# A two-block transformer on one core: a ninth weight slot, a reordered start, later router loads, and twelve modulation units moved to the end of the second mixture

**Profiler page.** How to read it: one execution, slowest core, us unless ns; L and a number is a source line. 1 busy time by engine, 2 the same in 40 slices (tenths; PEclk the granted TensorE clock), 3 DMA queues, 4 the chain that set the end, 5 groups by cost and what they waited for, 6 DMA issues and landing times. The chain is left out here.

```text
span 2653.7 us, 43423 instructions
## 1 busy us (share of the span) xinstructions
PE 2169.2 (82%) x18238; PEld 1522.3 (57%) x18238; DVE 1247.2 (47%) x1974; ACT 775.6 (29%) x1303; POOL 213.7 (8%) x207
## 2 busy tenths in 40 slices
PE   5999999896874899887767766899998887768765
PEld 3977776894442789543334334677777644334333
DVE  3367676544223444543333336666545643234334
ACT  4266666321112423211111114444423311011112
POOL 2001000001101000000000002111111100000001
PEclk8999999996997999899989887999999999889988
DMA  9167776628997323899999992211113699999995
GB/s 355 42 208 240 228 237 208 73 90 351 371 419 296 102 96 119 307 389 390 419 414 411 415 391 73 72 49 42 49 42 128 226 377 407 408 411 417 414 413 224
DMA packets 211850, 684.69 MB, mean 258 GB/s; under 512 B 23021, under 2 KB 122038, under 8 KB 152502
## 3 DMA queue, kind: packets, MB, share of 16 engines
q1 hardware_dynamic: 198742, 646.01, 64.4%
q0 software_dynamic: 8912, 21.04, 2.3%
q10 hardware_dynamic: 3984, 14.68, 1.4%
HBM read 671.68 MB, written 21.00 MB: 261 GB/s over the span
## 5 line engine op out<-in xcount | busy, mean ns | idle before, releaser
L220 PE MATMUL PS<-second 128*128 128x256 f32 (+1 forms) x4944 | 932.3, 346 | 56.5 <-DVE second L250 21.8
L220 PE MATMUL PS<-ring,arena 128*32 128x256 f32 (+5 forms) x7520 | 680.2, 459 | 280.8 <-DMA ring<-in_moe_w_down 120.5
L220 PEld LDWEIGHTS PS<-second 128*128 128x128 f32 x4944 | 762.3, 193 | 202.0 <-issue 32.5
L220 PEld LDWEIGHTS PS<-ring,arena 128*32 128x32 f32 (+2 forms) x7520 | 339.6, 125 | 570.2 <-issue 393.7
L220 PE MATMUL PS<-arena 128*128 128x128 f32 (+9 forms) x1872 | 320.4, 357 | 28.5 <-DVE arena L239 11.3
L232 ACT ACTIVATE arena<-PS 128x512 f32<-128x512 f32 (+1 forms) x217 | 106.1, 489 | 599.5 <-PE PS L220 498.6
L220 PEld LDWEIGHTS PS<-arena 128*128 128x128 f32 (+4 forms) x1872 | 180.2, 162 | 147.0 <-issue 100.9
L239 DVE TENSOR_TENSOR arena<-PS,arena 128x512 f32<-128x512 f32 (+1 forms) x305 | 210.6, 690 | 110.2 <-PE PS L220 83.5
L232 ACT ACTIVATE arena<-arena 128x128 f32<-128x128 f32 (+4 forms) x299 | 176.1, 589 | 201.3 <-DVE arena L239 70.5
L239 DVE TENSOR_TENSOR arena<-arena,PS 128x256 f32<-128x256 f32 (+1 forms) x77 | 41.0, 532 | 407.3 <-PE PS L220 406.1
L239 DVE TENSOR_TENSOR second<-ring,second 128x1024 fp32r<-128x1024 f32 (+1 forms) x90 | 149.0, 1656 | 159.0 <-ACT second L232 153.2
(11 more groups left out here) (160 smaller groups left out, 1221.5 us busy)
## 6 DMA issues: line engine op xcount, KB each, us to landing
ring<-in_moe_w_down SPq DMA_DIRECT2D x152, 1024.0 KB, 11.4
ring<-in_moe_w_up SPq DMA_DIRECT2D x150, 1024.0 KB, 11.4
ring<-in_moe_w_gate SPq DMA_DIRECT2D x142, 1024.0 KB, 12.1
ring<-in_ada_w SPq DMA_DIRECT2D x48, 1024.0 KB, 5.4
ring<-in_w_mod SPq DMA_DIRECT2D x22, 1024.0 KB, 7.4
ring<-in_gdn_in_w SPq DMA_DIRECT2D x32, 512.0 KB, 4.1
ring<-in_hg_w_in SPq DMA_DIRECT2D x24, 512.0 KB, 6.8
arena<-in_moe_w_gate SPq DMA_DIRECT2D x12, 1024.0 KB, 8.4
```

The costliest lines, as they stand in the source:

```text
L220: return P.e.matmul(o, l, r, start=st, stop=sp)
```

**Timings so far.**

- time, median of 3: 2655.65 us (2650.84 to 2662.92)
- the profiled execution: 2655.89 us, span 2653.7 us
- TensorE (PE) busy: 2169.2 us (82%)
- VectorE (DVE) busy: 1247.2 us (47%)
- ScalarE (ACT) busy: 775.6 us (29%)
- mean granted TensorE clock: 0.923
- read from HBM: 671.68 MB, 261 GB/s over the span

**Computes.**

```python
def first_block(...):                      # HGRN2 mixer, then 16 experts, top 2
    mod = silu(c) @ w_mod + b_mod          # 1024 x 6144: shift, scale, gate, twice
    mod_c = silu(c_ctx) @ w_mod + b_mod
    x = x + g1 * hgrn2_mixer(modulate(x, ...), modulate(ctx, ...))
    x = x + g2 * moe_ffn(modulate(x, norm2_g, sh2, sc2))
    return rms_norm(x, final_g)

def second_block(x, ...):
    cs = silu(c_2)
    for i in range(2):
        mod = cs @ ada_w[i] + ada_b[i]     # 1024 x 6144 for each layer
        sh1, sc1, gt1, sh2, sc2, gt2 = split(mod, 6)
        h = rmsnorm(x, norm_w[i, 0]) * (1 + sc1) + sh1
        y = short_conv_mixer(h) if i == 0 else gated_deltanet_mixer(h)
        x = x + gt1 * rmsnorm(y, norm_w[i, 1])
        h = rmsnorm(x, norm_w[i, 2]) * (1 + sc2) + sh2
        y = hier_moe(h)                    # 64 experts, top 2 in one group, and a shared one
        x = x + gt2 * rmsnorm(y, norm_w[i, 3])
    return x
```

**Change tried.** The diff does four things. A ninth ring slot ("spare", 8 KB a partition) takes part in the three mixtures; the scratch space for software DMA descriptors is set to 8192 bytes. The start waits with the first value weight until modulation unit 6 has landed, and units 10 and 11 are multiplied in the middle of the first value product. The router weights of the next mixture are loaded after the last expert's weights and no longer in the fifth group of experts. Units 60 to 71 are no longer in the mixer's passes: the remaining units are laid out two or four to a pass, with each group's turning matmuls in the next pass, and the twelve are loaded behind the second mixture's last expert, multiplied ahead of the delta mixer's first transposes, and turned while its gates are computed. What depends on them is computed there.

```diff
+    spare = sb("spare", [128, 2048])
-        a = ring[:, s * 2048:s * 2048 + n] if s < RINGN else view(EXTRA[s], n)
+        a = ring[:, s * 2048:s * 2048 + n] if s < RINGN else spare[:, 0:n] if s == SPARE else view(EXTRA[s], n)
...
+    LATE = 15
+    crep_late = view(28928, 8, 32)
+    mrows_late = [view(29952 + 256 * i, 256) for i in range(3)]
...
     def mod_pe(n):
-        which = MODS[n // 24][1]
         w, g, r = unit("mod", n, k=2), n // 4, n % 4
-        b = PS[:, 3, 0:256]
-        P.wait_ge(at("ld", "mod", n), at("crep"), at("ev", "mod", g - 1) if r == 0 and g else None)
+        late = g >= LATE
+        rep_ = crep_late if late else crep[MODS[n // 24][1]]
+        if late:
+            b = take(state["late"], "modb", g, done=("ev", "mod", g)) if r == 0 else bank("modb", g)
+        else:
+            b = PS[:, 3, :]
+            P.wait_ge(at("ev", "mod", g - 1) if r == 0 and g else None)
+        P.wait_ge(at("ld", "mod", n), at("crep late") if late else at("crep"))
         for k in range(2):
             for j in range(4):
...
+        S.wait_ge(at("ld", "mod", 6))
         load2(slots(1), cols_of(w_in, F), "v", 0)
+        S.wait_ge(at("ld", "mod", 7))
...
-        for n in range(8, 12):
+        for n in range(8, 10):
             mod_pe(n)
...
                 for half in range(2):
+                    if half:
+                        mod_pe(10)
+                        mod_pe(11)
                     for k in range(8):
...
     MODS_OF = [[] for _ in range(16)]
-    for n in range(13, 72):
-        MODS_OF[(n - 13) // 4].append(n)
+    MODS_OF[0] = [15]
+    for it, n in enumerate((4, 2, 2, 4, 4, 4, 2, 2, 4, 4, 4, 2, 2, 4)):
+        MODS_OF[it + 1] = [MODS_OF[it][-1] + 1 + j for j in range(n)]
+    ENDS = [ms[-1] // 4 if ms and ms[-1] % 4 == 3 else None for ms in MODS_OF]
...
+            elif it and ENDS[it - 1]:
+                mod_turn_pe(ENDS[it - 1], state["body"])
             mods_pe(ms[0:1])
...
-            if n == 4 and m.i < 2:
-                router_sp(MO[m.i + 1])
         count = count_of(m, S)
         moe_load(m, turn, m.NP - 1, (2,))
+        if m.i < 2:
+            router_sp(MO[m.i + 1])
...
         elif m.shared:
+            for n in range(4 * LATE, 72):
+                mod_sp(n, turn)
             S.wait_ge(at("ps", "cm", m.i, m.NB - 1, 3, 1))
...
+            if m.i == 1:
+                G.wait_ge(at("ps", "cm", m.i, m.NB - 1, 0, 0))
+                fill(crep_late, 0.0)
+                gcp(crep_late[:, :, 0], sc[:, 16:24], "crep late")
...
     def gates_first_pe():
         turn = state["all"]
+        state["late"] = banks(5, 6, 7)
+        for n in range(4 * LATE, 72):
+            mod_pe(n)
         transposed2_pe(XN, "hG", turn, "m1")
...
+        for g in range(LATE, 18):
+            mod_turn_pe(g, turn)
...
-        moe_sp(MO[0], slots(4, 5, 6, 7, 0, 1, 2, 3))
+        moe_sp(MO[0], slots(SPARE, 4, 5, 6, 7, 0, 1, 2, 3))
         conv_sp()
-        moe_sp(MO[1], slots(0, 1, 2, 3, 4, 5, 6, 7))
+        moe_sp(MO[1], slots(SPARE, 0, 1, 2, 3, 4, 5, 6, 7))
         gdn_sp()
-        moe_sp(MO[2], slots(1, 2, 3, 0, 4, 5, 6, 7))
+        moe_sp(MO[2], slots(SPARE, 1, 2, 3, 0, 4, 5, 6, 7))
...
-    nc = bacc.Bacc("TRN2", target_bir_lowering=False, num_devices=1)
+    nc = bacc.Bacc("TRN2", target_bir_lowering=False, num_devices=1, dynamic_dma_scratch_size=8192)
```

More of the change, by code:

```diff
@@ L171, in program @@
     d_ring = [sem(f"d_ring{i}") for i in range(8)]
-    d_more = [sem(f"d_more{i}") for i in range(11)]
+    d_more = [sem(f"d_more{i}") for i in range(12)]
     names_of_loads = ("xc", "xl", "stage", "rows", "z0", "z1", "zq", "x", "wba", "x2", "router0", "router1", "router2",
@@ L283, in program @@
     EXTRA = {8: 14336, 9: 4096, 10: 6144, 11: 29768, 12: 23040, 13: 27136, 14: 25088, 15: 14336, 16: 15360, 17: 8192, 18: 10240}
+    SPARE = 19
     def unit(*label, k=8, n=2048):
         s = slot_of.get(label, 0)
-        a = ring[:, s * 2048:s * 2048 + n] if s < RINGN else view(EXTRA[s], n)
+        a = ring[:, s * 2048:s * 2048 + n] if s < RINGN else spare[:, 0:n] if s == SPARE else view(EXTRA[s], n)
         return a.rearrange("p (k n) -> p k n", k=k)
@@ L430, in mod_sp, with mod_rows @@
         load(turn, MODS[n // 24][0][r:r + 256, c:c + 1024].rearrange("(k p) n -> p k n", p=128), 2, ("ps", "mod", n), "mod", n)
+    LATE = 15
+    crep_late = view(28928, 8, 32)
+    mrows_late = [view(29952 + 256 * i, 256) for i in range(3)]
+    def mod_rows(g):
+        return mrows_late[g - LATE] if g >= LATE else mrows[g % 2]
     def mod_pe(n):
-        which = MODS[n // 24][1]
         w, g, r = unit("mod", n, k=2), n // 4, n % 4
-        b = PS[:, 3, 0:256]
-        P.wait_ge(at("ld", "mod", n), at("crep"), at("ev", "mod", g - 1) if r == 0 and g else None)
+        late = g >= LATE
[6 more added lines that the diff above has]
+        P.wait_ge(at("ld", "mod", n), at("crep late") if late else at("crep"))
         for k in range(2):
             for j in range(4):
-                i = mm(b[32 * j:32 * j + 32, :], crep[which][:, 2 * r + k, :], w[:, k, 256 * j:256 * j + 256], r == 0 and k == 0, r == 3 and k == 1)
+                i = mm(b[32 * j:32 * j + 32, 0:256], rep_[:, 2 * r + k, :], w[:, k, 256 * j:256 * j + 256], r == 0 and k == 0, r == 3 and k == 1)
         i.then_inc(*P.mark("ps", "mod", n))
@@ L445, in mod_turn_pe @@
         for f in range(2):
-            i = tr(b[:, f * 128:(f + 1) * 128], mrows[g % 2][:, f * 128:(f + 1) * 128])
+            i = tr(b[:, f * 128:(f + 1) * 128], mod_rows(g)[:, f * 128:(f + 1) * 128])
         i.then_inc(*P.mark("ps", "modt", g))
@@ L451, in mod_ac @@
         if n % 4 == 3:
-            A.wait_ge(at("ps", "mod", n), at("ps", "modt", g - 2) if g > 1 else None)
-            act(mrows[g % 2], PS[:, 3, 0:256], ACT.Copy, "ev", "mod", g)
+            late = g >= LATE
+            A.wait_ge(at("ps", "mod", n), at("ps", "modt", g - 2) if 1 < g < LATE else None)
+            act(mod_rows(g), bank("modb", g)[:, 0:256] if late else PS[:, 3, 0:256], ACT.Copy, "ev", "mod", g)
     def mod_ve(g):
@@ L706, in hgrn_sp @@
         half_sp(1, 0, ("ps", "v", 2, 2))
+        turn = slots(0, SPARE, 4)
+        state["slots"][4] = ("ps", "v", 3, 2)
+        for n in range(12, 15):
+            mod_sp(n, turn)
         ahead_sp(0)
-        turn = slots(0, 4)
-        state["slots"][4] = ("ps", "v", 3, 2)
         ahead_sp(1)
-        mod_sp(12, turn)
         for it in range(16):
@@ L793, in mods_pe @@
             mod_pe(n)
-            if n > 12 and n % 4 == 0:
-                mod_turn_pe(n // 4 - 1, state["body"])
     def hgrn_pe():
@@ L804, in hgrn_pe @@
             pass
-        mods_pe((12,))
+        mods_pe((12, 13, 14))
         for it in range(16):
@@ L810, in hgrn_pe @@
             if it == 15:
-                mod_turn_pe(17, state["body"])
-                state["banks"][3] = ("ev", "mod", 17)
+                mod_turn_pe(14, state["body"])
+                state["banks"][3] = ("ev", "mod", 14)
                 state["all"] = banks(*ALL)
                 gated_half_pe(hg2, "g", 0, 0, state["all"], latent)
+            elif it and ENDS[it - 1]:
+                mod_turn_pe(ENDS[it - 1], state["body"])
             mods_pe(ms[0:1])
@@ L914, in hgrn_ac @@
             if it == 14:
-                state["pairs"]["turn"] = Turn((1, 0), {0: ("ps", "mod", 71), 1: ("ps", "z", 15)})
+                state["pairs"]["turn"] = Turn((1, 0), {0: ("ps", "mod", 59), 1: ("ps", "z", 15)})
                 high(("ps", "g", 0, 1), "g", 0)
-            if MODS_OF[it]:
-                mod_ac(MODS_OF[it][2])
+            for n in MODS_OF[it]:
+                mod_ac(n)
             if it < 13:
@@ L1007, in output_ve @@
             tt(og[:, :, hc], og[:, :, hc], bank("o", it).rearrange("p (t c) -> p t c", c=128), ALU.add, "ev", "o", it)
[L1009 to L1012, removed]
     def hgrn_ve():
@@ L1027, in hgrn_ve @@
             turned_ve(it)
-            if 1 <= it < 15:
-                mod_ve(it + 2)
             scores_ve(it)
+            if 1 <= it < 15 and ENDS[it - 1]:
+                mod_ve(ENDS[it - 1])
             if it % 2 == 0 and 2 <= it <= 12:
@@ L1035, in hgrn_ve @@
             if it == 15:
-                mod_ve(17)
+                mod_ve(14)
                 low("g", 1)
@@ L1194, in turn_gated_ve, with mods_used_ve @@
             tt(oT[1][:, k, :], bank("oT", k), oT[0][:, k, :].bitcast(f32), ALU.subtract, "ev", "oT", k)
+    def mods_used_ve(i, s, label):
+        ab(abn[i][s], colD[:, 32 * i + 16 * s:32 * i + 16 * s + 8], m2[i], 3 * s)
+        tt(gts[i][s], m2[i][:, 24 * s + 16:24 * s + 24], colD[:, 32 * i + 16 * s + 8:32 * i + 16 * s + 16], ALU.mult, label)
     def gate_ve():
@@ L1198, in gate_ve @@
         meet(V, "hgrn")
[L1199 to L1202, removed]
+        for i, s in ((0, 0), (0, 1), (1, 0)):
+            mods_used_ve(i, s, "gts")
         V.wait_ge(at("hs"), at("ld", "rows"))
@@ L1267, in gate_gp, with mixed_gp @@
```

(37 more changed lines are left out.)

**Predicted.** TensorE was taken to bound the first mixer's passes, loads the mixtures. Passes -11, start -2, ninth slot -7, router loads -1 and late units +8 summed to -13 us: 2642 us, range 2626 to 2658.

**After the run.** The kernel now needs 1.1% more time.

The changed kernel is slower: 2684.51 us, median of 6 (2677.31 to 2696.59), against 2653.39 us for the kernel before in the same runs. The ratio is 1.0114, with a 95% interval of 1.0085 to 1.0144. The profiled execution has a span of 2681.7 us, 28.0 us more than before.

A forecast was written before the change was run, and what follows sets the result against it.

The forecast's parts named there:

- The passes give 11 us, because twelve units fewer leave TensorE less work: First mixer's passes: TensorE bounds; twelve units fewer are at most 13 us, VectorE takes some back, so -11 us.
- The adverse case named: Late units at half clock behind late loads, passes give only 6 back, no mixture gain: 2672 us; slower had chance 0.10.
- The start gives 2 us, by a shorter wait for unit seven: Start: holding the first value weight until unit six has landed shortens the last load wait, 4.01 us, by 2.
- The ninth slot gives the mixtures 7 us, the later router loads 1: Mixtures, bound by loads: one more megabyte starts early, 2.5 us each, about -7; router loads leave the saturated stretch, -1.
- The late units cost 8 us behind the second mixture: End of second mixture: twelve units stand ahead of all transposes, which end near 1630 instead of 1623 us: +8.
- the forecast's own sum: End of second mixture: twelve megabytes take 30 us at 411 GB/s, begin after 1580, last land near 1618 to 1622.

**Why the prediction was wrong.**

The forecast was 2642 us, a gain of 0.5%; measured was a loss, 2684.5 against 2653.4 us (ratio 1.0114). The main cause is the way the remaining modulation units were laid out in the mixer's passes, not the move of the twelve. The passes took 350.0 us from the first pass's scores (a pass's group of 24 matmuls of 128x64 by 128x64) to the last's, against 322.8 before. With the old layout of four units a pass put back, and the twelve units still computed late, they took 312.6 us and the kernel 2642.7 us (ratio 0.9939): the layout alone is worth about 42 us by the two times, or 46 by the two ratios, since the kernels were timed on different chips.

How the layout costs it was shown in parts. Four units make a group: ScalarE copies its sum out of the group's PSUM bank, TensorE turns it with two transposes, VectorE adds the bias. In the kernel before, a group ended with the third unit of a pass; ScalarE's copy found it done 1.5 us earlier, and the next group's first unit and the turn came 6 to 7 us behind the copy. In the changed kernel groups end with a pass's last unit. Three things follow:

- The copy stands ahead of the next weight split in ScalarE's stream. In one pass it waited 6.01 us for the last unit; then followed the split, VectorE's half and clamp (in every second pass also ScalarE's exponentials), and only then was the last output's bank emptied, which TensorE needed. With the copy alone put behind the next pass's output copy, the same split started 3.4 us before the next pass's scores and not 0.2 us, the passes fell from 350.0 to 332.5 us and the kernel to 2663.5 us.
- Where the turn stands is not the cause by itself. With the turn alone put back to the end of the pass, the passes took 351.4 us and the kernel 2692.4 us, and TensorE waited for the same bank at the scores.
- With copy and turn both put back the passes still took 328.9 us. The next group's first unit now waited for ScalarE to empty the one PSUM bank that all groups share, seven times, 16.1 us in all, 10.1 of them in three waits behind passes that had only one or two units. The old layout, without this wait, is 16.3 us shorter; the two numbers are close, but they are not the same thing, because the old layout has waits of its own at the end of the mixer and none for loads. How much is due to the shared bank and how much to the short passes is open.

The Trainium skill, on its page "Trainium Architecture — The Big Picture", section "Inside one NeuronCore", says that each engine has its own instruction stream and that the engines synchronize only through semaphores. The section does not say in which order a stream is worked off. This trace shows ScalarE's in order: the weight split at 289.57 us had nothing to do with the copy at 289.09 us, and started 0.09 us after that had ended. So a late copy delays what stands behind it, related or not.

Point by point, against what was forecast:

- "The passes give 11 us, because twelve units fewer leave TensorE less work": this was right and was measured at 10.2 us with the old layout. TensorE's waits stayed about even there, 23 us before and 25 us: 5.4 us for the loads of the last units went, and waits for VectorE and ScalarE in the passes without units came. The failed step is that the twelve units were priced as work taken away, and the rearrangement of the others, which was in the same diff, as nothing. The changed kernel's passes read +27.2 us. The adverse case named, in which the passes still give 6 us and the kernel takes 2672 us, had the sign wrong in the same place; the measured time is 12 us beyond it.
- "The start gives 2 us, by a shorter wait for unit seven": the wait was 4.02 us, 4.01 before, although the first value weight now went out at 36.10 us and not at 21.21. Unit seven did start 1.9 us sooner (41.21 against 43.09 us), but nothing of it was left at the first pass's scores, which came 0.7 us later; where it went was not looked for.
- "The ninth slot gives the mixtures 7 us, the later router loads 1": too small. With these changes and the reordered start alone the kernel took 2638.9 against 2657.0 us (ratio 0.9927). The first mixture was 7.2 us shorter, the second 8.4 us, against 2.5 each from one more megabyte ahead; the third only 1.8 us. Slot and router loads were not run apart, so how the two share this is open.
- "The late units cost 8 us behind the second mixture": 14.9 us up to the delta mixer's first gate matmuls and 6.8 us more in that mixer, of which 3.0 us also show with the three other changes alone. The failed step is when the loads can start. By the forecast's own sum (30 us of transfers that end near 1618 to 1622 us) they were taken to start at about 1588 us; they were issued at 1601.87 us, after TensorE's last expert matmul at 1600.89, and nine of the twelve units waited for theirs. With nine loads left out the stretch was 11.0 us shorter. The transposes ended at 1644.3 us and not at 1630; 5 to 7 us of both differences are only that the changed kernel reached this place later. That the branch of the extra experts holds the slots is read from the code and fits these times, and those with nine loads left out (last expert matmul 1595.87 us, first late load 1596.61 us); it was not run apart.
- Nothing was said of the delta mixer's gates. There the late modulation makes a round trip through memory, from GpSimd's issue at 1669.53 us to VectorE's use at 1685.00 us, and TensorE stands 4.56 us for it (2.86 us before at the same matmuls). That is part of the 6.8 us, of which 5.7 are lost within 50 us of the first gate matmuls; the rest is open.

The timelines of that round trip in the changed kernel, GpSimd, then VectorE, then TensorE:

```profile
1669.53 1.27 POOL L1293 DMA_DIRECT2D ab_d<-nrm  x1 [47.55 <-DVE small L240]
1680.36 0.73 POOL L1297 DMA_DIRECT2D small<-ab_d  x1 [9.57 <-DMA ab_d<-nrm]
```
```profile
1685.00 0.69 DVE L259 COPY arena<-small 128x1024 f32<-128x1024 f32 x1 [1.68 <-DMA small<-ab_d]
```
```profile
1685.74 3.35 PE L221 MATMUL PS<-wrt,arena 128*128 128x73 f32 x16 [4.56 <-DVE arena L259]
```

Open too: the stretch between the last pass and the first mixture is 5 to 9 us shorter in every kernel without the twelve units in the passes, with the old layout too (144.2 to 148.6 us against 153.2, and 152.8 with the three changes alone). In the kernel before TensorE has gaps there that the trace gives no releaser for (1.03, 0.76 and 3.09 us between 524 and 536 us); what they are was not tried.

**What to carry to other kernels.**

When work is taken out of a tightly interleaved loop, price the new places of what stays as well: for each small helper (a copy, a turn, an addition) ask what its input now waits for, and what stands behind it in its engine's stream. A copy of 0.39 us, placed where it waits for the last matmul of a pass, cost the fifteen passes 17.5 us. Before work is moved into a gap, find when its loads can be issued, not only when the transfers would have room: here they went out 1 us after the last expert's matmul, some 5 us after the transfers had run dry, and by the code the slots were held by the counts of a branch that was not taken.

**What the runs showed of the hardware.**

- The waits of 3 to 6 us in the passes brought TensorE's granted clock down: 0.93 from 200 to 300 us, 1.00 before. A unit behind such a wait took 1.94 us and not 1.07, which is near the ratio of the two levels, 1.2 and 2.4 GHz. So a wait costs more than its own length. The fall can come later than the next unit: with copy and turn both put back, the unit behind a wait of 4.18 us still took 1.07 us, and the 24 projection matmuls behind it 7.34 us, against 5.74 in other passes.
- From 1620 to 1640 us, with a wait before each unit, the granted clock was 0.62, but it did not set the pace: the units that waited for their loads started about 2.6 us apart (1616.13 to 1637.12 us for nine of them), and with nine loads left out all twelve took 10.57 us.
- The write and the read of the late modulation (128 x 16 floats each way) took 15.5 us from the issue of the one to the use of the other.
